# Gated delta rule in a float32 block chain: the two token tiles of a half in step, projections per column tile between the hops, and weight splits moved ahead of the residual sums

## The edit

In mixer C a half now runs both of its token tiles in step: every hop issues the matmuls of t = 0 and then of t = 1. The halves follow each other. The buffers of a half are laid out as two sets of five that several values share, and the masked scores lie in the place of `v`. Norms of q and k share one sum and one reciprocal. Some products with a column (`beta`, `exp` factors) are scales of ScalarE's copies, and the strict mask is left to the level masks. The projections advance by one column tile (24 matmuls) at a hop, at every second or fourth hop in the levels; a block's SiLU comes after the rounding of the next block's weights. Accumulator banks are split into pools. The `cwo` product is advanced between the hops of the last output norm. In every `site`, all weight splits that stood between the sums of the two token tiles now stand ahead of both.

```diff
-def drive_c(decays, chains, filler, finished):
+def slower(chain, n):
+    for i in itertools.count():
+        step = next(chain, "end") if i % n == 0 else None
+        if step == "end":
+            return
+        yield step
+
+def drive_c(decays, front, states, out, rows, filler, finished):
     weave(decays, filler, finished)
-    while "cv4" not in finished:
-        next(chains[0], None)
-        finished.add(next(filler, None))
-    for _ in chains[1]:
-        next(chains[0], None)
-    for _ in chains[0]:
-        pass
+    until(filler, finished, "ck2")
+    weave(front(0, "norm"), filler, finished)
+    until(filler, finished, "cv2")
+    weave(front(0, "start"), filler, finished)
+    weave(front(0, "levels"), slower(filler, 2), finished)
+    until(filler, finished, "cv6")
+    weave(beside(states(0), front(1, "norm"), ), slower(filler, 4), finished)
+    weave(front(1, "start"), slower(filler, 4), finished)
+    weave(front(1, "levels"), slower(filler, 4), finished)
+    until(filler, finished, "cz2")
+    weave(beside(out(0), states(1)), filler, finished)
     until(filler, finished, "all")
+    weave(out(1), rows, finished)
+    until(rows, finished, "all")
...
# tensor: a filler step is one column tile
+                        for j in range(2):
+                            for k in range(KD):
+                                end = (name, m) if k == KD - 1 and j else ()
+                                tile(name, k, m + j, halves(t)[:, j, :], h_pair, k == 0, k == KD - 1, *end)
+                            yield "%s%d" % BLOCKS_C[i - 2] if j == 0 else None
...
# tensor: the levels of both token tiles
                         for n in range(1, LEVELS):
-                            pe.wait_ge(*V["c_um", c, n])
...
+                            for t in range(TT):
+                                c, v = (half, t), chains[half, t]
+                                pe.wait_ge(*V["c_um", c, n])
+                                if n == 1:
+                                    pe.wait_ge(*S["c_X", c])
+                                four(("c_T", c, n), mm_of(lambda j: v.um[:, j, :], lambda j: v.X[:, j, :]), S, "c_T", c, n)
                             yield
+                            for t in range(TT):
+                                c, v = (half, t), chains[half, t]
+                                pe.wait_ge(*S["c_T", c, n])
+                                pe.wait_ge(*V["c_xt", c, n - 1])
+                                if n < LEVELS - 1:
+                                    four(("c_P", c, n), ...)
+                                four(("c_Q", c, n), ...)
                             yield
...
# scalar (vector alike, with cut_weights): the filler
                 def filling():
-                    for name, m, done in FILL_C:
-                        settle()
-                        come(name, m)
-                        yield done
+                    for i, (name, m) in enumerate(BLOCKS_C):
+                        if i < 2:
+                            continue
+                        round_weights(limit(end_of[name, m] - 2))
+                        end_c(i - 2)
+                        yield "%s%d" % BLOCKS_C[i - 2]
+                        begin_c(i - 1)
+                        yield
...
# vector: site (scalar alike, with round_weights)
             def site(sec, nk):
                 if nk:
-                    cut_weights(min(limit(group_at(sec, nk - ahead_of[sec] - 1)), group_at(sec, nk - 1)))
+                    cut_weights(limit(group_at(sec, nk - ahead_of[sec] - 1)))
                 for t in range(TT):
                     for n in range(2):
                         part_x = x_tok[:, t, n * 512:(n + 1) * 512]
...
                         root_of(sec, t)
-                    if nk and t == 0:
-                        cut_weights(limit(group_at(sec, nk - ahead_of[sec] - 1)))
                 features(sec, pair_of[sec])
```

More of the change, by code:

```diff
@@ L1 @@
+import itertools
 import math
@@ L534, in build @@
             HEAD_NORM["fk", l] = one.fk, heads_of(one.t_b), one.t_c, one.sel
-        for half, v in enumerate(chains):
-            for name, x in (("cq", cc.q), ("ck", cc.k), ("co", cc.q)):
-                HEAD_NORM[name, half] = x[:, v.hs, :], v.sq, v.rs, cc.sel
+        for half in range(2):
+            HEAD_NORM["co", half] = cc.q[:, 4 * half:4 * half + 4, :], cc.sq[half][0], cc.rs[half], cc.sel
         gain_of, shift_of, eps_of = {}, {}, {}
@@ L554, in tensor, with take @@
         def tensor(pe):
[L555 to L560, removed]
+            users, seen = [None] * 8, [-1]
+            pools, turn = {"all": range(8), "fill": range(3), "chain": range(3, 8), "rows": range(4), "end": range(4, 8)}, {}
+            def take(key, signal, *freed, at=None, pool="all"):
+                i = pools[pool][turn.get(pool, 0) % len(pools[pool])] if at is None else at
+                turn[pool] = turn.get(pool, 0) + (at is None)
                 if users[i] is not None:
@@ L629, in project_tokens, with rows_product, row_steps @@
                             third.then_inc(*W(sec, t))
-            def rows_product(sec, pair, nk, operand, first=True):
-                acc = {(t, n): take(("acc", sec, t, n), V, "x", sec, t, n) for t in range(TT) for n in range(2)}
+            def rows_product(sec, pair, nk, operand):
+                for _ in row_steps(sec, pair, nk, operand):
+                    pass
+            def row_steps(sec, pair, nk, operand, pool="all"):
+                acc = {(t, n): take(("acc", sec, t, n), V, "x", sec, t, n, pool=pool) for t in range(TT) for n in range(2)}
                 main = nk - ahead_of[sec]
@@ L644, in products @@
                     out = acc[t, n][:, :]
-                    pe.matmul(out, x_hi, hi, start=first and k == 0, stop=False)
+                    pe.matmul(out, x_hi, hi, start=k == 0, stop=False)
                     pe.matmul(out, x_hi, lo, start=False, stop=False)
@@ L955, in decays @@
                     yield
-                    t = take("c_cols", S, "c_cols")
+                    t = take("c_cols", S, "c_cols", pool="chain")
                     pe.wait_ge(*S["c_ekd"])
@@ L964, in decays, with four @@
                     yield
-                def four(key, fn, *freed):
-                    t = take(key, *freed)
+                def four(key, fn, *freed, pool="chain"):
+                    t = take(key, *freed, pool=pool)
                     for j in range(4):
@@ L1033, in chain @@
[L1033 to L1045, removed]
@@ L1046, in chain @@
-                        four(("c_o", c), outp, S, "c_o", c)
-                        yield
-                    yield from head_norm(("co", half))
-                    until(filler, finished, f"cz{h0}")
+                            for t in range(TT):
+                                c, v = (half, t), chains[half, t]
+                                pe.wait_ge(*V["c_um", c, n])
+                                if n == 1:
+                                    pe.wait_ge(*S["c_X", c])
+                                four(("c_T", c, n), mm_of(lambda j: v.um[:, j, :], lambda j: v.X[:, j, :]), S, "c_T", c, n)
@@ new lines, in front @@
+                            yield
+                            for t in range(TT):
+                                c, v = (half, t), chains[half, t]
+                                pe.wait_ge(*S["c_T", c, n])
+                                pe.wait_ge(*V["c_xt", c, n - 1])
+                                if n < LEVELS - 1:
+                                    four(("c_P", c, n), mm_of(lambda j: v.Xt[:, j, :], lambda j: v.T1[:, j, :]),
+                                         V, "c_Xn", c, n)
+                                four(("c_Q", c, n), mm_of(lambda j: v.T1[:, j, :], lambda j: v.Xt[:, j, :]),
+                                     V, "c_xt", c, n)
@@ new lines, in front, with states, both @@
+                            yield
+                def states(half):
+                    h0, (v, w) = 4 * half, (chains[half, t] for t in range(TT))
+                    c, d = (half, 0), (half, 1)
+                    pe.wait_ge(*V["c_xt", c, LEVELS - 1])
+                    four(("c_n", c), mm_of(lambda j: v.Xt[:, j, :], lambda j: v.vt[:, j, :]), S, "c_n", c)
+                    four(("c_kt", half), turn_of(lambda j: cc.k[:, h0 + j, v.tk]), S, "c_kt", half)
+                    four(("c_qg", half), mm_of(lambda j: cc.sel[0:8, h0 + j, :], lambda j: cc.eg[:, w.tk]), V, "c_qg", half)
+                    yield
+                    pe.wait_ge(*S["c_kt", half])
+                    four(("c_st", half), mm_of(lambda j: v.kt[:, j, :], lambda j: v.vt[:, j, :]), S, "c_st", half)
+                    pe.wait_ge(*S["c_n", c])
+                    four(("c_o", c), mm_of(lambda j: v.T1[:, j, :], lambda j: v.att[:, j, :]), S, "c_o", c)
+                    yield
+                    pe.wait_ge(*S["c_st", half])
```

(239 more changed lines are left out.)

257 lines of the change are left out of this document (105 added, 152 removed).

## The program it belongs to

```python
def mixer_c(x, w_in, conv_w, a_log, dt_bias, norm_g, w_out):
    proj = x @ w_in                                         # q, k, v, z: 1024 columns each; b, a: 8 each
    qkv = silu(causal_dwconv_2(proj[..., :3 * C_WIDTH], conv_w))
    z = proj[..., 3 * C_WIDTH:4 * C_WIDTH]
    ...
    q = q * lax.rsqrt(jnp.sum(q * q, -1, keepdims=True) + NORM_EPS)
    k = k * lax.rsqrt(jnp.sum(k * k, -1, keepdims=True) + NORM_EPS)
    beta = sigmoid(b_logit)
    g = -exp(a_log) * softplus(a_in + dt_bias)
    o = gated_delta_rule(q, k, v, g, beta)
    o = o * lax.rsqrt(jnp.mean(o * o, -1, keepdims=True) + NORM_EPS) * norm_g
    return (o * silu(z)) @ w_out

def gated_delta_rule(q, k, v, g, beta):                     # per head; chunks in order
    diff = gc[..., :, None] - gc[..., None, :]
    decay = where(tril, exp(diff), 0)
    amat = where(strict, (k * beta) @ k.T * decay, 0) + eye
    u = triangular_solve(amat, v * beta)
    w = triangular_solve(amat, k * beta * exp(gc))
    attn = q @ k.T * decay
    # step: v_new = u - w @ state; o = qg @ state + attn @ v_new; state = state * glast + kdec.T @ v_new
```

## Where the time went without the edit

| | before |
|---|---|
| median of 3 runs | 2593.67 us (2583.48 to 2595.55) |
| the profiled execution's own time, its span | 2592.95 us, 2590.9 us |
| mean granted clock of TensorE | 0.921 |
| PE busy | 2263.8 us (87%), 15006 matmuls |
| DVE, ACT busy | 1554.8 us (60%), 1146.0 us (44%) |
| chain of waits: PE, DVE, ACT | 72%, 17%, 6% |
| mixer C from its first block to the end of the delta rule | about 2002 to 2311 us of the span |

### One profiled run, no edit

One profiled execution on the slowest core, in us unless ns is written; L12 is line 12 of the kernel. 1 busy time (PEld: TensorE's weight loads), 2 busy tenths in 40 slices (PEclk: granted clock), 3 DMA queues, 4 the chain that ended last, 5 costly groups with the idle time before them and its releaser, 6 DMA issues.

```text
span 2590.9 us, 36975 instructions
## 1 busy us (share of the span) xinstructions
PE 2263.8 (87%) x15006; PEld 2068.7 (80%) x15006; DVE 1554.8 (60%) x2013; ACT 1146.0 (44%) x1448; POOL 11.0 (0%) x24
## 2 busy tenths in 40 slices
PE   2988988997988988999998379998998688878997
PEld 2977987986977987989987369977997668868985
DVE  6665477775664477755546756546555565547545
ACT  2444444553454445644434344434443642335433
POOL 0000000000000000000000000000000000000000
PEclk9998888998998898999998679998998888988998
DMA  7753535774753444655544136534553220035541
GB/s 290 239 195 136 185 123 179 235 235 139 240 192 137 166 143 151 195 188 188 186 156 147 38 108 238 186 123 177 183 189 120 94 79 1 17 114 209 186 162 49
DMA packets 109913, 409.30 MB, mean 158 GB/s; under 512 B 12304, under 2 KB 12304, under 8 KB 108208
## 3 DMA queue, kind: packets, MB, share of 16 engines
q1 hardware_dynamic: 107568, 392.22, 44.5%
q0 software_dynamic: 2176, 14.71, 1.5%
HBM read 405.83 MB, written 1.05 MB: 157 GB/s over the span
## 4 chain that ended last, share of the span: by engine, by line
PE 72%; DVE 17%; ACT 6%; issue 4%; DMA 1%; DVEq 0%; ACTq 0%; SPq 0%
PE psum L576 14%; PE psum L577 14%; PE psum L578 14%; PE psum L645 6%; PE psum L647 5%; PE psum L646 5%; DVE cut_lo L1672 4%; PE psum L973 3%; DVE work L1629 3%; ACT work L1139 3%; DVE work L1640 3%; ACT cut_hi L1148 2%; DVE work L1636 1%; PE psum L701 1%; PE psum L621 1%
## 5 line engine op out<-in xcount | busy, mean ns | idle before, releaser
L1672 DVE TENSOR_TENSOR cut_lo<-raw,cut_hi 128x1024 fp32r<-128x1024 f32 x649 | 779.4, 1222 | 481.9 <-ACT cut_hi L1148 480.3
L576 PE MATMUL psum<-h_hi,cut_hi 128*128 128x256 f32 x3328 | 974.4, 293 | 65.8 <-DVE cut_lo L1672 60.2
L577 PE MATMUL psum<-h_lo,cut_hi 128*128 128x256 f32 x3328 | 964.2, 290 | 0.0
L578 PE MATMUL psum<-h_hi,cut_lo 128*128 128x256 f32 x3328 | 962.9, 289 | 0.0
L1148 ACT ACTIVATE cut_hi<-raw 128x1024 fp32r<-128x1024 f32 x649 | 663.3, 1052 | 438.5 <-PE psum L578 243.9
L576 PEld LDWEIGHTS psum<-h_hi,cut_hi 128*128 128x128 f32 x3328 | 662.0, 199 | 81.9 <-issue 71.9
L577 PEld LDWEIGHTS psum<-h_lo,cut_hi 128*128 128x128 f32 x3328 | 662.2, 199 | 1.4 <-issue 1.4
L578 PEld LDWEIGHTS psum<-h_hi,cut_lo 128*128 128x128 f32 x3328 | 660.5, 198 | 0.0
L645 PE MATMUL psum<-cut_hi,g_hi 128*128 128x512 f32 x656 | 259.7, 396 | 8.5 <-DVE cut_lo L1672 5.9
L1139 ACT ACTIVATE work<-psum 128x512 f32<-128x512 f32 (+5 forms) x240 | 137.9, 575 | 273.3 <-PE psum L973 72.6
L646 PE MATMUL psum<-cut_lo,g_hi 128*128 128x512 f32 x656 | 258.6, 394 | 0.0
(11 more groups left out here) (152 smaller groups left out, 1950.4 us busy)
## 6 DMA issues: line engine op xcount, KB each, us to landing
raw<-in_stream SPq DMA_DIRECT2D x745, 512.0 KB, 4.3
work<-in_ln_rows POOLq DMA_DIRECT2D x6, 1024.0 KB, 5.1
work<-in_tab POOLq DMA_DIRECT2D x2, 1664.0 KB, 7.2
work<-in_tabc POOLq DMA_DIRECT2D x1, 1088.0 KB, 5.2
x_tok<-in_x POOLq DMA_DIRECT2D x1, 1024.0 KB, 10.0
work<-in_taba POOLq DMA_DIRECT2D x1, 1024.0 KB, 5.1
out<-x_tok SPq DMA_DIRECT2D x1, 1024.0 KB, 3.9
work<-in_c_row SPq DMA_DIRECT2D x1, 512.0 KB, 3.7
```

What stands on the lines that cost most here:

```text
L576: pe.matmul(out, hi, pair[0][:, k, :], start=first, stop=False)
L577: pe.matmul(out, hi, pair[1][:, k, :], start=False, stop=False)
L578: third = pe.matmul(out, lo, pair[0][:, k, :], start=False, stop=last)
L1672: dve.tensor_tensor(cut_lo[slot_of[n]], raw[s % RAW_SLOTS][:, :, :], cut_hi[slot_of[n]].bitcast(F32), ALU.subtract).then_inc(*LO(n))
```

## Expected

No engine was taken as saturated in mixer C: 1711 matmuls need 202 of 309 us at the dense rate. 2594 - 50 (mixer C) - 32 (sites) = 2512 us, stated as 2518 us because some sites may differ, range 2480 to 2560.

## Measured

The kernel now needs 3.3% less time.

The changed kernel takes 2505.68 us, the median of 4 runs (2503.02 to 2508.41), against 2593.26 us for the kernel before (4 runs): a ratio of 0.9669, 95% interval 0.9642 to 0.9697, 87.6 us less. Measured again beside 7 other runs of the kernel before it took 2504.82 us, ratio 0.966 (0.9638 to 0.9681).

A forecast was written before the change was run, and what follows sets the result against it.

The forecast's parts named there:

- The sites: Residual sites: weight splits ahead of both sums fall under the product's last matmuls; about 4 us at some 8 sites, 32 us.
- Mixer C: From 2002 to 2311 us: fillers in waits and the later SiLU win back half of 107 us, about 50 us.
- the 107 us: In mixer C: of 309 us, the time beyond 202 us of dense matmuls, lost to waits and lower clock.
- the delayed SiLU: Projection blocks of mixer C: takes one handover out of each block; no size of its own given.
- The way to the other side: Mixer C: 28 filler steps add about 3 us each, sums wait for late weights; about 2625 us, chance of slower 0.05.

## Looking back

### Why the prediction was right

The main cause of the 87.6 us is twofold, and each part was run alone. Moving the weight splits of the residual sites ahead of the sums, with mixer C as before, made the kernel 58.5 us faster (2538.4 us); the new mixer C with the old sites made it 45.3 us faster (2551.6 us). Together they give 87.6 us (2505.7 us). The prediction, 2518 us with a range of 2480 to 2560, had both mechanisms and the direction right. Its two terms were both off, in opposite ways, and the errors cancelled: that the sum came within 12 us is in part luck.

**The sites: predicted 4 us at each of 8 sites, 32 us.** Too small; alone they gave 58.5 us. At a typical site TensorE's gap before the second transposes fell from 7.97 to 2.45 us, 5.5 us. The term was sized by the splits alone (4.6 us), less a discount. The chain of waits showed a second part that I did not count: with the splits between them, the sums of token tile 1 began 4.4 us after the start of the last product matmul; moved, the first of them begins 0.6 us ahead of that matmul. Up to mixer C, the traces differ by 46.6 us over eight sites, of which 7.4 us show also with the new mixer C and the old sites, so with identical instructions up to there, 6.1 of them in the first 330 us; 39.2 / 8 = 4.9 us each. That is a mean: from one site's transposes to the next, the run with the new sites alone is 0.7 to 6.4 us shorter than the run with the new mixer C alone. Behind them come the sites of `cwo` (2.7 us) and f2d1 (5.6 us), both measured with the old mixer C.

**That it is the place of the splits, and not the undisturbed sums.** With the same splits behind both sums, the kernel took 2557.7 us, 52.9 us more than with the splits ahead. The gap before the transposes stayed short, 2.44 us, but VectorE's 4.63 us of splits then stood ahead of the features and TensorE waited 6.33 us there, against 0.68 us in the changed kernel. The splits have to run under the product, and they can: in the changed kernel their roundings began 11 us ahead of its last matmul.

**Mixer C: predicted half of the 107 us of waits and lower clock, about 50 us.** Too large; the traces show 37.4 us for it alone (355.1 to 317.7 us). The rest of that run's 45.3 us is about the 7.4 us ahead of mixer C, in work that did not change. The prediction put it down mainly to projections that fill the waits of norms, starts and state hops, and for a second part to the delayed SiLU. The weights of the two were the wrong way round. With no projection between the hops of the levels, of the states of the first half and of the start of the second, the kernel took 2513.4 us and mixer C 324.1 instead of 315.4 us: the weave there is worth at most 8 or 9 us, and more than half of that is one wait near the end. A level had only half a microsecond of gap, and a column tile that costs 2.83 us elsewhere costs 2.17 us in it. My expectation ahead of that run, 25 to 35 us, was wrong, though the row with the 0.66 us gap stood in the prediction. With each block's SiLU put back right behind its convolution the kernel took 2526.1 us: that order alone is worth about 20 us (20.5 us of mixer C's stretch, about half of what mixer C gained). In the first part ScalarE waited 29.9 us for VectorE's convolutions there, and 4.6 us in the changed kernel, where it rounds the next weights in that time. If the two effects add up, they leave some 8 of the 37.4 us to the rest: lockstep, shared norms, fewer vector operations, the `cwo` product advanced early. None of these was taken out alone. What lockstep gives, the first thing that the change is named for, is therefore not shown; the fillers and the SiLU order were tested only on top of it.

**Where the rest of the 107 us stayed.** Mostly in mixer C's ends. The first part issues 619 matmuls in 109.5 us at a granted clock of 0.81, and the last 229 in 65.4 us at 0.83. The largest single gap, 15.7 us, is TensorE waiting for ScalarE to empty an accumulator bank of the projections, while ScalarE goes through the decays with their table loads and rounds weights between them. The kernel before has no gap of this length in mixer C (7.97 us at the site, 7.02 in its first part), and the new mixer C with the old sites has it too, so it came with the new mixer C. These are ScalarE's rows in the kernel after:

```profile
1962.69 1.28 ACT L1209 ACT_TABLE_LOAD   x1
1963.99 0.41 ACT L1209 ACTIVATE work<-work 8x256 f32<-8x256 f32 x1
1964.42 1.28 ACT L1209 ACT_TABLE_LOAD   x1
1965.71 0.51 ACT L1209 ACTIVATE work<-work,col 8x256 f32<-8x256 f32 x1
1966.24 1.28 ACT L1209 ACT_TABLE_LOAD   x1
```

The copy that frees the bank starts at 1974.79, and TensorE goes on at 1975.44.

**Why the parts do not add up.** They come to 103.8 us, 16 more than the whole. Part of this is the comparison: the parts were measured beside 2596.95 us for the kernel before and the whole beside 2593.26, so with one value for both the excess is 9 to 12.5 us. The profiles, all against the same one of the kernel before, give 54.3 + 44.8 = 99.1 us for the parts and 88.9 us for the whole, 10.2 us too much, and show where. Up to mixer C it is 46.0 + 7.4 - 46.6 = 6.8 us: the start, with the same instructions, was 5.6 and 6.1 us shorter in the two single runs and 6.2 us in the whole at about 330 us, and the sum of the parts counts this twice. Behind the cwo site it is 5.6 + 0 - 2.6 = 3.0 us, and in mixer C with its site 2.7 + 37.4 - 39.7 = 0.4 us. Why the stretch behind cwo is longer is open, and so is why the kernel before starts later.

The cwo site gains little with either mixer, 2.7 and 2.3 us. With the new one all eight splits stand ahead of the sums, and one of them has to wait for its weights (chain of the kernel after; two more pieces of 0.02 us left out):

```profile
2236.47 2.37 DVE cut_lo L1773 x2
2238.86 5.09 DMA raw<-in_stream
2243.97 1.07 ACT cut_hi L1218
2245.05 0.02 issue
2245.07 0.04 DVE cut_lo L1773
2245.10 1.11 issue
2246.21 0.69 DVE x_tok L1741
```

**The way to the other side**, fillers in VectorE's and ScalarE's order that delay each hop by 3 us, did not come about: the level with a tile is 2.17 us longer and that replaces 2.83 us outside. Its other half, sums that wait for weights, is seen at the cwo site alone, where the chain holds 5.09 us of waiting for a transfer.

### What to carry to other kernels

Work for the next stage that shares an engine with the closing sums of this one belongs under the matmuls that still run, as soon as its buffers are free, not between or behind the sums; here that was about 5 us at each of eight places, in the mean. But see that its data has landed: at the `cwo` site, where it had not, the sums waited for it. And in a pipeline over two engines that hand a block back and forth, put an independent piece of work into the handover first (about 20 us here) before filling the gaps of the busiest engine, whose size the timeline tells beforehand (0.5 us a level here, 8 us at most in all).

### What the runs showed of the hardware

With the same instructions, the same engine busy throughout, 50 us held 353 matmuls at a granted clock of 0.90 and 379 at 0.97. Two profiles of the changed kernel itself show both (378 at 0.97, 354 at 0.90, from 250 to 300 us). The place of the lower level (1.2 of 2.4 GHz) moved from execution to execution: a point behind the same instructions was reached at 327.0 and 331.8 us in these two, and at 333.2 us in the kernel before. Between the first two the difference was gone at 895 us; between the kernel before and the one with the new mixer C alone 7.4 us stayed until mixer C. Differences of 5 us between two profiles in a stretch that did not change are of this size.

A table load took 1.28 us in the rows above, and the next activation began 0.01 to 0.02 us behind it. The Trainium skill, "ScalarE: Activation LUTs", section "What ACT_TABLE_LOAD costs", gives 1283 ns for the load, which the trace bears out, and a further 1380 ns of drain for each switch, which these rows do not show as a gap on either side.
